# Hymba block: attention queries in front of the third key projection, DeltaNet queries beside the attention keys, gate products of raw inputs in column groups

**Profile.** One profiled execution on the slowest core, in us unless ns is written; L12 is line 12 of the kernel. 1 busy time (PEld: TensorE's weight loads), 2 busy tenths in 40 slices (PEclk: granted clock), 3 DMA queues, 4 the chain that ended last, 5 costly groups with the idle time before them and its releaser, 6 DMA issues.

```text
span 407.4 us, 6552 instructions; the slowest of 8 cores (402.8 to 407.4 us)
## 1 busy us (share of the span) xinstructions
PE 387.9 (95%) x2512; PEld 330.0 (81%) x2512; DVE 281.9 (69%) x428; ACT 254.7 (63%) x370; POOL 116.0 (28%) x99
## 2 busy tenths in 40 slices
PE   0999999979999999999999999999998999999996
PEld 0785788858888988889999878898776888888895
DVE  2895845768776738985322276675479999999881
ACT  4865758768778744446664334325486997697750
POOL 6013514357785414023421184402240000000000
PEclk9999989999999999999999999999999999999999
DMA  6940110445534053217834994311899999999911
GB/s 198 337 141 2 51 54 1 88 127 120 155 80 146 11 160 103 105 51 238 176 120 128 240 347 151 137 53 54 228 322 311 325 339 339 343 326 316 352 53 51
DMA packets 34959, 70.07 MB, mean 172 GB/s; under 512 B 16560, under 2 KB 16752, under 8 KB 34928
## 3 DMA queue, kind: packets, MB, share of 16 engines
q1 hardware_dynamic: 34784, 69.64, 54.9%
q10 hardware_dynamic: 144, 0.00, 0.0%
HBM read 67.51 MB, written 2.13 MB: 171 GB/s over the span
## 4 chain that ended last, share of the span: by engine, by line
PE 83%; DMA 6%; DVE 4%; issue 3%; POOL 1%; ACT 1%; SPq 1%; DVEq 0%; POOLq 0%
PE ps L1389 30%; PE ps L455 24%; PE ps L1403 4%; DMA RAW_B<-units 3%; DMA BR<-gate_table 3%; PE ps L1597 2%; PE ps L1586 2%; PE ps L1325 2%; PE ps L1356 2%; PE ps L1545 1%; PE ps L1531 1%; PE ps L1468 1%; PE ps L1556 1%; PE ps L1460 1%; PE ps L1489 1%
## 5 line engine op out<-in xcount | busy, mean ns | idle before, releaser
L1389 PE MATMUL ps<-HT,SPLIT_B 128*128 128x512 f32 (+2 forms) x768 | 155.0, 359 | 9.9 <-DVE HT L942 9.3
L1389 PEld LDWEIGHTS ps<-HT,SPLIT_B 128*128 128x128 f32 x768 | 131.3, 192 | 26.9 <-issue 11.0
L445 POOL TENSOR_TENSOR SPLIT_B<-RAW_B,SPLIT_B 128x1024 fp32r<-128x1024 f32 x16 | 38.3, 2392 | 86.5 <-ACT SPLIT_B L440 86.5
L455 PE MATMUL ps<-SPLIT_X,H2T 128*128 128x512 f32 (+1 forms) x204 | 45.6, 379 | 0.0
L455 PEld LDWEIGHTS ps<-SPLIT_X,H2T 128*128 128x128 f32 x204 | 36.5, 188 | 7.3 <-issue 0.3
L440 ACT ACTIVATE SPLIT_B<-RAW_B 128x1024 fp32r<-128x1024 f32 (+1 forms) x24 | 25.2, 1049 | 9.3 <-DMA RAW_B<-units 8.9
L445 DVE TENSOR_TENSOR SPLIT_X<-RAW_Y,SPLIT_X 128x1024 fp32r<-128x1024 f32 x24 | 28.2, 1219 | 0.2 <-ACT SPLIT_X L440 0.2
L815 ACT ACTIVATE PT<-ps 128x512 f32<-128x512 f32 (+1 forms) x16 | 6.1, 434 | 32.5 <-PE ps L1545 32.5
L440 ACT ACTIVATE SPLIT_X<-RAW_Y 128x1024 fp32r<-128x1024 f32 x24 | 24.1, 1054 | 1.2 <-PE ps L455 0.9
L1403 PE MATMUL ps<-HO,RAW_B 128*128 128x128 f32 (+1 forms) x192 | 24.8, 280 | 0.0
L455 PE MATMUL ps<-SPLIT_X,HIDT 128*128 128x512 f32 x96 | 24.0, 395 | 0.0
(11 more groups left out here) (228 smaller groups left out, 728.2 us busy)
## 6 DMA issues: line engine op xcount, KB each, us to landing
RAW_B<-units SPq DMA_DIRECT2D x53, 512.0 KB, 9.0
RAW_Y<-units SPq DMA_DIRECT2D x32, 512.0 KB, 11.8
RAW_X<-units SPq DMA_DIRECT2D x16, 512.0 KB, 11.1
XT<-x_cols SPq DMA_DIRECT2D x8, 512.0 KB, 10.5
BIAS<-bias_rows SPq DMA_DIRECT2D x8, 320.0 KB, 10.5
GR<-gate_table SPq DMA_DIRECT2D x8, 256.0 KB, 6.0
BR<-gate_table SPq DMA_DIRECT2D x8, 256.0 KB, 7.0
blocks<-NL SPq DMA_DIRECT2D x32, 16.0 KB, 1.6
```

The costliest lines, as they stand in the source:

```text
L445: eng.tensor_tensor(split(j, 1)[:, cols], raw(j)[:, cols], split(j, 0)[:, cols].bitcast(F32), ALU.subtract).then_inc(lo_pool if lo_on_pool ...
L455: mm = pe.matmul(o, left(part), right(other)[:, n * o.shape[-1]:(n + 1) * o.shape[-1]], start=(first and part == 0 and other == 0), stop=( ...
L1389: mm = pe.matmul(ps[:, bank, col:col + (m1 - m0) * P].rearrange("p (m c) -> p m c", c=P), split(t, part)[:, tokens(k)], HT[:, m0:m1, other ...
```

**Timings so far.**

| what | value |
|---|---|
| median of 3 runs | 415.31 us (410.33 to 464.95) |
| profiled execution, its own time | 409.1 us |
| profiled execution, span of the slowest core | 407.4 us |
| TensorE busy | 387.9 us (95%) |
| VectorE, ScalarE, GpSimd busy | 281.9, 254.7, 116.0 us |
| chain that ended last | TensorE 83%, DMA 6%, VectorE 4% |
| longest waits of TensorE | 9.3 us at the start (HT), 2.5 us at L1452 (SQ_LO) |
| mean granted TensorE clock, core 0 | 0.995 |

**Reference program.**

```python
def rms_norm(x, g):
    xf = x.astype(jnp.float32)
    y = xf * lax.rsqrt(jnp.mean(xf * xf, axis=-1, keepdims=True) + EPS)
    return (y * g.astype(jnp.float32)).astype(x.dtype)

def l2norm(t):
    return t * lax.rsqrt(jnp.sum(t * t, axis=-1, keepdims=True) + EPS)
...
# chunked_band_attention(q, k, v, q_g, k_g, rel_bias)
    q = rms_norm(q, q_g).astype(f32)
    k = rms_norm(k, k_g).astype(f32)
...
# gated_delta_rule(q, k, v, beta_logit, alpha_logit, a_log, dt_bias)
    q = l2norm(q.astype(f32)) * (Dk ** -0.5)
    k = l2norm(k.astype(f32))
    beta = jax.nn.sigmoid(beta_logit.astype(f32))
    g = -jnp.exp(a_log.astype(f32)) * jax.nn.softplus(alpha_logit.astype(f32) + dt_bias.astype(f32))
...
    gc = jnp.cumsum(g.reshape(B, nc, CHUNK, H).transpose(0, 3, 1, 2), axis=-1)
...
    sol = lax.linalg.triangular_solve(eye + L, rhs, left_side=True, lower=True, unit_diagonal=True)
...
# reference: one layer, x is 1 x 1024 x 1024
        h = rms_norm(x, norm_mix_g[l])
        proj = jnp.einsum('bsd,de->bse', h, w_in[l])
        a_q, a_k, a_v, d_qkv, d_z, d_beta, d_alpha = jnp.split(proj, splits, axis=-1)
        a_out = chunked_band_attention(...)          # 8 heads of 64
        a_out = rms_norm(a_out, attn_out_norm_g[l]).astype(x.dtype)
        d_qkv = jax.nn.silu(causal_depthwise_conv(d_qkv, conv_w[l]))
        o = gated_delta_rule(...)                    # 4 heads of 128
        o = rms_norm(o, dn_out_norm_g[l]) * jax.nn.silu(z)
        mix = jnp.concatenate([a_out, d_out], axis=-1)
        x = x + jnp.einsum('bse,ed->bsd', mix, w_out[l])
        h = rms_norm(x, norm_ffn_g[l])
        x = x + jnp.einsum('bsf,fd->bsd', jax.nn.silu(gate) * up, w_down[l])
```

**Modification.** The order of the units becomes DK, DK, four Q, DK, DK, four DV, K and DQ in turn, four V, four Z. The four Q units share one PSUM bank and are copied out, squared, summed and scaled together (own_sums, own_rs, own_norm); the same is done for the four DQ units, with one SiLU for all. The Q units stand between the first two DK units and the gate products. The gate products are plain fp32 products of the raw input XT with weights that already hold the gain (16 products, in two halves): four blocks of 32 PSUM rows each sum two of the eight k blocks, and the matrix fold adds the four when the rows are turned. The gate rows are turned at block 4 of the third DK unit (6 before), summed at block 1 of the fourth (4 before) and turned back at block 4 of it (7 before); VectorE copies the sums ahead of the third DK unit's convolution steps. HO is made on ScalarE in eight steps, on GpSimd in one before.

```diff
-KINDS = ["DK"] * 4 + ["DV"] * 4 + ["K", "Q"] * 4 + ["DQ", "V"] * 4 + ["Z"] * 4
+KINDS = ["DK"] * 2 + ["Q"] * 4 + ["DK"] * 2 + ["DV"] * 4 + ["K", "DQ"] * 4 + ["V"] * 4 + ["Z"] * 4
...
-SUMS = ("DK", "DQ", "K", "Q")
+SUMS = ("DK", "K")
...
+SIDE_AT = {THIRD: (0, SIDE_K), THIRD + 1: (1, SIDE_K)}
+SIDE_AT.update({t: (t - 2, 1) for t in range(THIRD + 2, LAST["DV"] + 3)})
+
+
+def behind(t):
+
+    return -1 if KINDS[t] == "Q" else 1 if t == THIRD else t - 1
+
+
+def banks_of(t):
+
+    return t - THIRD if t in (THIRD, THIRD + 1) else -1 if t < THIRD else t - 2
...
-        GT = SQX[0:2 * NGATE, 1, :]
+        QSQ, QRS = RAW_B[:, RAW_BASE, 0:HALF], RAW_B[:, RAW_BASE, HALF:D]
+        GT = SQX[:, 1, :]
...
+        GATE_BANK = (3, 0)
...
-                    if j == 6:
+                    if j == THIRD + 4:
...
-                pool.tensor_copy(gate_parts[:, :, 0, :], gate_raw[:, :, :]).then_inc(G["parts"], 1)
-                pool.wait_ge(G["parts"], 1)
-                pool.tensor_tensor(gate_parts[:, :, 1, :], gate_raw[:, :, :], gate_parts[:, :, 0, :].bitcast(F32),
-                                   ALU.subtract).then_inc(G["parts"], 1)
                 pool.wait_ge(gain_in, 32)
-                for k in range(KT):
-                    pool.wait_ge(x_in[k], 16)
-                pool.wait_ge(N["sum"], KT - 1)
-                pool.tensor_tensor(HO[:, :, :], XT[:, :, T - HALO - P:T],
-                                   gain_mix_col[:, :].unsqueeze(2).to_broadcast([P, KT, HALO + P]), ALU.mult).then_inc(N["own"], 1)
-                pool.wait_ge(N["own"], 1)
+                pool.tensor_tensor(gate_w[:, :, 0:NGATE], gate_raw[:, :, :],
+                                   gain_mix_col[:, :].unsqueeze(2).to_broadcast([P, KT, NGATE]), ALU.mult).then_inc(G["parts"], 1)
+                pool.tensor_scalar(gate_w[:, :, NGATE:BLOCK], ident[:, 0:1].unsqueeze(1).to_broadcast([P, KT, BLOCK - NGATE]),
+                                   0.0, None, ALU.mult).then_inc(G["parts"], 1)
...
+            def own_input(act, k):
+                act.activation(HO[:, k, :], XT[:, k, T - HALO - P:T], ACT.Copy, scale=gain_mix_col[:, k:k + 1]).then_inc(N["own"], 1)
...
+            def queries_out(act):
+
+                act.wait_ge(unit_used, LAST["Q"] + 1)
+                act.activation(flat(Q[:, :, :]), ps[:, 2, :], ACT.Copy).then_inc(evac_done, NPAIR)
+
+            def own_square(act, t):
+
+                if t == FIRST["K"]:
+                    parts_ready(act, THIRD + 1)
+                    act.activation(QSQ[:, :], flat(Q[:, :, :]), ACT.Square).then_inc(N["sq"], 1)
+                if t == FIRST["V"]:
+                    act.wait_ge(conv_done, convs_to(LAST["DQ"]))
+                    act.activation(flat(DQ[:, :, :]), flat(DQ[:, :, :]), ACT.Silu).then_inc(silu_done, 1)
+                    act.preload_act_table_set(LN_EXP)
+                    act.wait_ge(silu_done, NHD + 1)
+                    act.wait_ge(N["mm"], 2)
+                    act.activation(QSQ[:, :], flat(DQ[:, :, :]), ACT.Square).then_inc(N["sq"], 1)
+
+            def own_rs(act, n):
+                act.wait_ge(N["mm"], n + 1)
+                if n == 1:
+                    act.activation(QRS[:, :], ps[:, 3, :], ACT.Ln, bias=eps_square_col[:, :], scale=1.0 / DHA
+                                   ).then_inc(N["rb"], 1)
+                else:
+                    act.wait_ge(N["sum"], KT + 2)
+                    act.activation(QRS[:, :], ps[:, 3, :], ACT.Ln, bias=eps_col[:, :]).then_inc(N["rb"], 1)
+                act.wait_ge(N["rb"], 2 * n + 1)
+                act.activation(QRS[:, :], QRS[:, :], ACT.Exp, scale=-0.5).then_inc(N["rb"], 1)
...
-                    dve.tensor_tensor(GT[:, cols], ps[0:2 * NGATE, 2 + half, :], RB[0:2 * NGATE, cols], ALU.mult
+                    dve.tensor_tensor(GT[:, cols], ps[:, GATE_BANK[half], :], RB[:, cols], ALU.mult
...
+            def own_norm(dve, n):
+                y = Q if n == 1 else DQ
+                dve.wait_ge(N["rb"], 2 * n + 2)
+                if n == 1:
+                    dve.wait_ge(J["const"], 3)
+                dve.scalar_tensor_tensor(out=flat(y[:, :, :]), in0=flat(y[:, :, :]),
+                                         scalar=gq_col[:, 0:1] if n == 1 else float(P) ** -0.5, in1=QRS[:, :],
+                                         op0=ALU.mult, op1=ALU.mult).then_inc(N["sum"], 1)
...
+                    if t == THIRD:
+                        dve.wait_ge(G["cum"], 2)
+                        dve.tensor_copy(gcum[:, :, :], ps[:, 3, 0:NT * NHD].rearrange("p (m c) -> p m c", c=NHD)
+                                        ).then_inc(G["dve"], 1)
...
+                    if t == FIRST["K"] + 3:
+                        own_norm(dve, 1)
+                    if t == FIRST["V"] + 2:
+                        own_norm(dve, 2)
...
-                    if t == 2:
-                        dve.wait_ge(G["cum"], 2)
-                        dve.tensor_copy(gcum[:, :, :], ps[:, 3, 0:NT * NHD].rearrange("p (m c) -> p m c", c=NHD)
-                                        ).then_inc(G["dve"], 1)
+                    if t == THIRD:
...
-                for k in range(KT):
-                    w = gate_parts[:, k, :, :].rearrange("p a c -> p (a c)")
-                    for other in range(2):
-                        mm = pe.matmul(ps[0:2 * NGATE, 2 + half, :].rearrange("p (m c) -> p m c", c=P), w,
-                                       HT[:, 4 * half:4 * half + 4, other, k, :], start=(k == 0 and other == 0),
-                                       stop=(k == KT - 1 and other == 1))
+                for n in range(KT // NBLK):
+                    for g in range(NBLK):
+                        k = n * NBLK + g
+                        mm = pe.matmul(ps[g * BLOCK:(g + 1) * BLOCK, GATE_BANK[half], :], gate_w[:, k, :],
+                                       XT[:, k, half * HALF:(half + 1) * HALF], start=(n == 0), stop=(n == KT // NBLK - 1))
                 mm.then_inc(G["mm"], 1)
 
             def gate_turn(pe):
                 pe.wait_ge(G["copied"], 2)
-                pe.wait_ge(J["const"], 1)
+                pe.wait_ge(J["const"], 2)
+                pe.wait_ge(evac_done, NPAIR)
...
+                if SIDE_AT.get(t, (0, -1))[1] == k:
+                    if t == THIRD:
+                        pe.wait_ge(G["copied"], 2)
+                    side(pe, SIDE_AT[t][0])
+                if t == THIRD and k == 4:
                     gate_turn(pe)
-                if t == 3 and k == 4:
+                if t == THIRD + 1 and k == 1:
                     gate_cum(pe)
-                if t == 3 and k == 7:
+                if t == THIRD + 1 and k == 4:
                     gate_rows_turn(pe)
+                if t == FIRST["K"] + 2 and k == 2:
+                    own_sums(pe, 1)
+                if t == FIRST["V"] + 1 and k == 1:
+                    own_sums(pe, 2)
...
+            def own_sums(pe, n):
+                pe.wait_ge(N["sq"], KT + n)
+                if n == 1:
+                    pe.wait_ge(S["nl"], NT)
+                    pe.matmul(ps[:, 3, :], ones_pair[:, :], QSQ[:, :], start=True, stop=False)
+                    mm = pe.matmul(ps[:, 3, :].rearrange("p (j c) -> p j c", c=P), ones_parts[0:2 * BLOCK, :],
+                                   EPS_ROWS[0:2 * BLOCK, T - P:T].unsqueeze(1).to_broadcast([2 * BLOCK, NPAIR, P]),
+                                   start=False, stop=True)
+                else:
+                    mm = pe.matmul(ps[:, 3, :], ones[:, :], QSQ[:, :], start=True, stop=True)
+                mm.then_inc(N["mm"], 1)
...
+                for t in range(FIRST["Q"], LAST["Q"] + 1):
+                    project(pe, t)
                 pe.wait_ge(G["parts"], 2)
+                pe.wait_ge(N["sum"], KT + 1)
                 for half in range(2):
                     gate_products(pe, half)
-                pe.wait_ge(consts, 2)
-                for t in range(2, NPROJ):
+                for t in range(THIRD, NPROJ):
```

More of the change, by code:

```diff
@@ L104 @@
                (1, 6), (1, 7))
+THIRD = LAST["Q"] + 1
+RAW_HEAD = {0: 0, 1: 1, 2: 2, 3: 3, 4: 0, 5: 1, THIRD: 2, THIRD + 1: 3}
 def raw_slot(j):
-    return j % RAW_BASE if j < W_OUT else (j - W_OUT) % RAW_RING
+    if j in RAW_HEAD:
+        return RAW_HEAD[j]
+    return (j - THIRD - 2) % RAW_BASE if j < W_OUT else (j - W_OUT) % RAW_RING
 def is_split(j):
@@ L150 @@
             SOLVE_FROM + 4: (18, 26), SOLVE_FROM + 5: (26, 29), SOLVE_FROM + 6: (29, BLOCK - 1)}
-SOLVED_AT = FIRST["DQ"] + 4
+SOLVED_AT = FIRST["Z"]
 MERGED = 1
 MERGE_UNIT = {QUERY_UNIT + 1 + 2 * m: m for m in range(MERGED)}
-ALTERNATE = range(FIRST["K"] + 1, W_OUT)
 def pair_at(t):
@@ L168, in turned_beside @@
     return t - 1 if t == PAIR_UNIT[-1] + 1 else -1 if t == PAIR_UNIT[-1] else t
+SPLITS = [j for j in range(W_OUT) if is_split(j)]
+HI_AT = {SPLITS[n - SPLIT_BASE]: SPLITS[n] for n in range(SPLIT_BASE, len(SPLITS))}
+LO_AT = {t: j for t, j in HI_AT.items() if t < THIRD}
```

(130 more changed lines are left out.)

**Outcome.** Slower: a run takes 7.0% more time than it did.

| what | before | after |
|---|---|---|
| median of all runs | 429.59 us (4 runs) | 440.77 us (440.17 to 444.85, 4 runs) |
| ratio, after to before | 1 | 1.0698, 95% interval 1.0543 to 1.0854 |
| profiled execution: time, span of the slowest core | 409.1, 407.4 us | 440.42, 438.7 us |
| TensorE busy | 387.9 us | 395.3 us |
| mean granted TensorE clock by core | 0.991 to 1.000 | 0.949 to 0.953 |

In some of the kernel's runs of before one die ran longer at a lower clock (up to 464.95 us); the ratio leaves these out, and in 19 later runs the kernel before took 411.75 us in the median, so the change costs some 29 us.

What follows compares the result with a forecast made beforehand. TensorE was taken to bound the kernel up to about 230 us; savings of 3.8 + 0.6 + 1.8 = 6.2 us took 410.3 us to 404, and 0.5 us for the DQ convolution made 404.5 us, range 399 to 411.

Steps and rivals of the forecast that it cites:

- Its own way to a slower kernel: Column groups do not overlap (7.4 us more), VectorE's lag reaches TensorE: about 421 us; slower by over 2% had 0.10.
- VectorE beside the solve: DQ convolution beside the triangular solve, VectorE already 8.87 us busy in 10; TensorE could stand: 0.5 us lost.
- the lag: VectorE running late beside the solve: some 6 us reaching TensorE in the slower case, 0.5 us in the main forecast.
- the DQ arithmetic of VectorE: DQ convolution steps on VectorE: up to 0.53 us each, four units of four steps, 8.4 us.
- Gate products: TensorE's gate products: four column groups overlap, about 3.8 us instead of 7.59 us, 3.8 us saved.
- The wait for SQ_LO: TensorE's 2.53 us wait, SQ_LO queued behind VectorE's gate-row waits; gate steps come sooner, so 1.8 us return.
- the merged sums for Q and DQ: TensorE's sums for Q and DQ: 20 small instructions, 2.7 us, become five, 2.1 us; 0.6 us saved.

**Why the prediction was wrong.**

**The main cause.** ScalarE runs its instructions in program order: it had evacuated the first K unit at 142.4 us, and squared it only at 153.0 us, behind a copy of weights that stood 9.62 us for its load. In the K units the change put the copy of a later unit's weights between the evacuation of K and the square of K. In the first three K units the buffer that these weights are loaded into comes free only when the DQ unit behind the K unit has been projected (at the first of them, projected by 144.5 us, the load also stands behind the solve's input in the DMA queue and starts at 146.4 us), so the copy waits for the load, and the square, and with it TensorE's sum of squares, wait too: 9.4, 5.2 and 5.3 us, with 0.65 us in the fourth K unit 20.5 us in all. Moving that copy behind the square and the next DQ unit's convolution, and nothing else, took the changed kernel from 440.8 to 412.1 us; putting it ahead of the square in two K units of the kernel before took that from 411.75 to 433.8 us. So the order is enough for a loss of this kind, and without it the loss is gone.

**What the waits cost beyond their length.** With the copy moved, TensorE's waits for squares and weights at this place fall from 24.6 us (20.5 for the K squares and 4.1 for the DQ squares) to 5.5 us (0.2, 0.4, and 4.9 for weights), by 19.1 us, and the time by 28.7 us. The other 9.6 us are not waits: TensorE's busy time, for the same 2,497 instructions, falls from 395.3 to 385.6 us. The traces show products at the lower clock there: it was 0.50 in the 10 us behind the first wait, and 48 products of a K unit took 9.1 to 9.3 us in the changed kernel, 7.4 us before.

**The step that failed.** The prediction said that the change is worth what it takes from TensorE's work, because TensorE was busy throughout, and sought the danger in VectorE alone; for a wait on ScalarE it had no term, and that wait measured 20.5 us. That TensorE never waited for ScalarE in the old order says nothing of a new order on ScalarE. The trace of before held the warning: ScalarE stood 4.9 us for that same kind of load there, behind the square, where it cost nothing; the change moves the copy to the other side of the square. These are its lines for the copy (hi_part; next_hi is called between the evacuation of K and its square, and the lines taken out at the end stood behind the whole unit):

```diff
+HI_AT = {SPLITS[n - SPLIT_BASE]: SPLITS[n] for n in range(SPLIT_BASE, len(SPLITS))}
...
             def next_hi(act, t):
-                if t + SPLIT_BASE not in ALTERNATE:
-                    hi_part(act, t + SPLIT_BASE)
+                if t in HI_AT:
+                    hi_part(act, HI_AT[t])
...
                     unit_act(act, t)
...
-                    if t + RAW_BASE in ALTERNATE and is_split(t + RAW_BASE):
-                        hi_part(act, t + RAW_BASE)
```

The prediction did not follow what each of these copies waits for. Its own way to a slower kernel, about 421 us, was another, and it did not happen: the column groups overlapped, and in the changed kernel VectorE scaled the last DQ unit at 211.09 us, just behind its projection (211.06 us).

**VectorE beside the solve: named, and too small.** The prediction put 0.5 us on the DQ convolution beside the triangular solve. With the squares of the K and the DQ units moved ahead of the copies of weights, VectorE scaled the last DQ unit 7.8 us after TensorE had projected it, and TensorE waited 4.2 us (3.6 to 4.9 us by core) for weights whose copy stood behind that unit on ScalarE, with the granted clock at 0.72 from 190 to 200 us. With part of the solve moved behind the DQ units as well, that wait went, but the merge then waited 3.3 to 7.2 us by core for the solve's result, and the kernel took 418.1 us. So the lag is the term that was mis-sized, and not the DQ arithmetic of VectorE, which was put too high (0.30 and 1.12 us a unit, 5.7 us for four, against 8.4 us forecast). That the lag reached TensorE through the weights hangs also on where the copy was moved to, behind the DQ unit's convolution; no run had it between the square and that convolution, so it is open whether the 4.2 us are VectorE's price or that of this place.

**Gate products: right.** Forecast 3.8 us, measured 3.64 us, 7.59 us before. Products on 32 columns each overlap four at a time: by an estimate from the sums of squares (0.47 us an instruction), the 32 instructions would take 15 us one after another. The Trainium skill, page "TensorEngine Tiling (Array Packing)", section "Theoretical Speedup", gives up to four times for a dimension of 32; this trace agrees with about four, 15 / 3.64 = 4.1.

**The wait for SQ_LO: misread.** The prediction took 1.8 us from a wait of 2.53 us. That wait was on one core (core 0) in the profiled execution before: 0.7 us on core 1, 0.2 us on the six others. After the change one core (core 3) shows 2.2 us, and the seven others 0.2 us. It belongs to a core in an execution and was no gain to be had everywhere.

**The sum.** The forecast was 404.5 us. With the squares of the K and DQ units moved ahead of the copies of weights the kernel is 0.35% faster than before (409.9 us, interval 0.07 to 0.63%). The gate products give 4.0 us (7.59 less 3.64), and the merged sums for Q and DQ some 0.9 us, from start to start (3.2 us before, 2.3 us there; 0.6 us was forecast). Against that stand the 4.2 us that TensorE waits for weights, and the clock behind that wait. This balance is read from the traces; no run takes its terms apart.

**What to carry to other kernels.**

When a diff reorders work on an engine that is not the bottleneck, read its queue in the new order, and ask of each instruction that waits for a load or a buffer which result for the bottleneck stands behind it. A wait of such an engine in the trace of before is a warning, not slack, once something that the bottleneck needs is put behind it. Price a wait of TensorE above its length where the trace shows the clock falling behind it, and check a wait on every core before counting on it.

**What the runs showed of the hardware.**

VectorE's solve steps stretch when GpSimd splits weights. The timeline of the changed kernel with the squares of the K and DQ units moved ahead of the copies of weights, VectorE and then GpSimd:

```profile
166.23 2.59 DVE L1158 TENSOR_TENSOR TMP<-YB,LB 128x220 f32<-128x220 f32 x1
168.85 0.39 DVE L1161 TENSOR_TENSOR YB<-YB,TMP 128x220 f32<-128x220 f32 x1
...
165.76 2.81 POOL L472 TENSOR_TENSOR SPLIT_B<-RAW_B,SPLIT_B 128x1024 fp32r<-128x1024 f32 x1 [6.67 <-ACT SPLIT_B L467]
```

A step on 128x220 took 2.59 us, the next on the same size 0.39 us; the long one ended 0.25 us after GpSimd's subtraction did; three more steps beside such splits took 2.35 to 2.46 us, so four splits took some 8 us from VectorE where it was short. The Trainium skill, page "SBUF — State Buffer", section "Who interferes with whom", says that a VectorE instruction with two inputs in SBUF contends with a GpSimd instruction that reads SBUF; the four steps agree.
